# Block scatters moved from ScalarE's queue to SP's, and the loads of inverse blocks asked for at other places

## The chip, the cores and the metric

One Trainium2 chip, the program on 8 of its cores; each core computes 128 of the 1024 output rows and works alone, with no exchange between cores. The metric is the device time of the slowest core in microseconds.

## The reference, cut to what matters

A post-norm decoder block: a layer norm, then a mixer with two branches (causal pooling, and a gated DeltaNet over chunks of 64 tokens), merged by sigmoid gates, then a mixture of experts by product keys. The part around the change is the DeltaNet branch. For each chunk and head it solves a unit lower triangular system:

```python
qkv = jax.nn.silu(_causal_depthwise_conv(qkv.astype(f32), conv_w.astype(f32)))
...
a_mat = jnp.where(strict, jnp.einsum('nbhid,nbhjd->nbhij', kb, kc) * decay, 0.0)
rhs = jnp.concatenate([vc * bc[..., None], kb * jnp.exp(gcum)[..., None]], axis=-1)
sol = lax.linalg.triangular_solve(eye + a_mat, rhs, left_side=True, lower=True, unit_diagonal=True)
...
def step(state, inp):
    qd, kd, uu, ww, at, cd = inp
    v_new = uu - jnp.einsum('bhck,bhkv->bhcv', ww, state)
    out = jnp.einsum('bhck,bhkv->bhcv', qd, state) + jnp.einsum('bhij,bhjv->bhiv', at, v_new)
    state = state * cd[..., None, None] + jnp.einsum('bhck,bhcv->bhkv', kd, v_new)
    return state, out
...
merged = jax.nn.sigmoid(gate_pool) * y_a + jax.nn.sigmoid(gate_delta) * y_b
```

## The kernel before, in words

The work is a row of stages, each a phase with its own semaphores and an all-engine barrier at its end (L97, L100): every engine, SP too, must have run through its program of the stage before any starts the next. Within a stage each engine runs a program written out by hand, in order. A DMA is issued by SP or by ScalarE, which each own a queue; an engine whose queue is full is held in the issue.

**Keys stage** (`keys_values_phase`, 0 to 279 us in the trace with the layer norm ahead of it). 16 blocks of 128 output channels (8 of keys, 8 of values) for all 1040 tokens. TensorE multiplies block n with weights split in a high and a low part; ScalarE copies the sums out, VectorE convolves and ScalarE applies silu. Between the blocks the matrices A (17 chunks, 4 pairs of heads) are made and stored in DRAM (`a_skewed`) by ScalarE's queue. Their 16x16 diagonal blocks are gathered back by SP (L422), 5 DMAs for each of 4 pairs, and inverted by VectorE in 15 rounds (L649 and L650, each longer than the one before), spread over blocks by `rounds_at`: rounds 1 to 7 after block 10's convolution, 8 to 10 after block 11's, 11 and 12 after 12's, 13 and 14 after 13's, 15 after 14's. Each round raises the semaphore `rows`. The result is `z_blocks` (BZ in the code). SP has zeroed the DRAM tensor `z_skewed` early in the stage and, as its last work there, loads the first two weight blocks of the next stage.

**Own stage** (`own_phase`, 280 to 369 us). 20 blocks of 128 channels for the core's own 144 columns (4 pooling, 8 queries, 8 of z), 512 KB of weights each, in four buffers: SP asks for block n once TensorE is through with block n-4 (L365). TensorE works on block n when ScalarE has copied out block n-2 (semaphore `taken`). In between, ScalarE issues the scatter of the inverted blocks from `z_blocks` to `z_skewed`, two DMAs ahead of its work on each of blocks 1 to 10 (L882): for slot 0, four of 128 pieces, and for slots 1 to 4, sixteen of 512 pieces, each piece 64 bytes. Then come the merge gates: 8 pieces of 1 MB of weights, in three buffers. Pieces 0 to 2 are asked for with own blocks 8, 12 and 16; piece g from 3 on when VectorE has split piece g-3 (semaphore `g_lo`, L792). ScalarE casts a piece (L873), VectorE subtracts (L951), TensorE multiplies (L349 to L351), and after each second piece ScalarE takes a sigmoid (L919). SP's last work is to wait for all scatters and to load chunks 0 to 3 of A and of the inverted blocks (`load_inverse`, L1020 and L1021, two DMAs of 128 KB per chunk, each with 2 outer rows of 64 KB in DRAM):

```python
q = c % DELTA_RING
sp.dma_start(k["AN"][q][:], whole(io["a_skewed"], c)).then_inc(k["a_in"][q], 16)
sp.dma_start(k["ZT"][q][:], whole(io["z_skewed"], c)).then_inc(k["z_in"][q], 16)
```

**Delta stage** (`delta_phase`, 376 to 514 us). Chunk 0 alone, then pairs of chunks; an order written out by `delta_order` runs on all engines. GpSimd masks A (L1085) once chunk c's A is in; TensorE and VectorE join the 16x16 inverses to 32 and 64 and step the state. Four buffers (`DELTA_RING`): SP loads chunk c from 4 on when chunk c-4 is done with (L1068 to L1075). The mix stage and the experts stage follow.

## Time and profile before

| | us |
|---|---|
| median of 3 runs | 1002.01 (1000.69 to 1002.39) |
| profiled execution, own time | 999.7 |
| its span on the slowest core (core 5) | 998.0 |
| spans of the 8 cores | 986.2 to 998.0 |
| TensorE busy | 786.5 (79%) |
| VectorE busy | 571.4 (57%) |
| ScalarE busy | 259.9 (26%) |
| GpSimd busy | 281.4 (28%) |
| DMA, SP's queue | 62.76 MB, 28356 packets |
| DMA, ScalarE's queue | 2.79 MB, 17824 packets |
| DMA, GpSimd's queue | 134.23 MB, 18432 packets |

The span runs from the first to the last instruction of the core; the execution's own time is 1.7 us longer. Busy shares are means over stages with different limits, so they do not say what bounds a stage; rows of the timeline of one stage do. "SPq" and "ACTq" rows are DMA issues of SP and ScalarE: their duration is how long the engine was held by the issue and says nothing on when the data lands.

### The profile page before, as it was taken

The page shows a single profiled execution, that of the slowest core. Times are in us where ns is not written, and L with a number is a line of the kernel's source. Part 1 is how long each engine was busy: PE and PEld are TensorE (multiplying, and loading weights), DVE is VectorE, ACT ScalarE, POOL GpSimd, SP SyncE. Part 2 cuts the span into 40 slices and gives each one's busy share as a digit, 9 for nine tenths or more (in the row PEclk, how much of TensorE's full clock was granted, in tenths as well). Part 3 has the DMA queues.
Part 4 walks back from the last instruction along what each step waited for, and adds up shares of the span by engine and source line. Part 5 has one row for each costly group of instructions (what it writes and reads, how often), then busy time and mean ns, then how long its engine had stood idle before and what let it go on. Part 6 is the DMA issues. An engine that isn't in the chain of part 4 may idle for free. (4 is left out here: it accounts for less than half of the span.)

```text
span 998.0 us, 13513 instructions; the slowest of 8 cores (986.2 to 998.0 us)
## 1 busy us (share of the span) xinstructions
PE 786.5 (79%) x5154; PEld 563.5 (56%) x5154; DVE 571.4 (57%) x1247; ACT 259.9 (26%) x539; POOL 281.4 (28%) x290
## 2 busy tenths in 40 slices
PE   1699999999977867999979778866667676767766
PEld 1479888899976746888854575322223222323322
DVE  5934756568842535777742374664646465654444
ACT  3534343323241632323210114121212121211111
POOL 5520011100000006787700032433334323332310
PEclk9999999999988997999989789898887988787789
DMA  6163223332068630111559669999999999999995
GB/s 195 63 76 81 48 49 67 71 70 79 9 197 244 210 127 28 41 39 38 164 210 310 219 193 337 335 341 327 333 341 325 345 333 342 331 335 336 331 333 188
DMA packets 64675, 200.63 MB, mean 201 GB/s; under 512 B 31188, under 2 KB 37844, under 8 KB 46692
## 3 DMA queue, kind: packets, MB, share of 16 engines
q0 software_dynamic: 18432, 134.23, 39.8%
q1 hardware_dynamic: 28356, 62.76, 21.5%
q10 hardware_dynamic: 17824, 2.79, 1.6%
q8 instruction: 41, 0.67, 0.3%
q14 instruction: 22, 0.18, 0.1%
HBM read 194.21 MB, written 5.55 MB: 200 GB/s over the span
## 5 line engine op out<-in xcount | busy, mean ns | idle before, releaser
L1563 PE MATMUL peer_acc<-peer_rows,peer_diag 128*128 128x512 f32 x176 | 95.1, 701 | 39.2 <-ACT peer_diag L1603 39.2
L1563 PE MATMUL peer_acc<-kT,peer_diag 128*128 128x512 f32 x168 | 90.4, 687 | 38.1 <-ACT peer_diag L1603 38.1
L1563 PE MATMUL peer_acc<-vT,peer_diag 128*128 128x512 f32 x168 | 89.1, 679 | 32.2 <-ACT peer_diag L1603 32.2
L1563 PEld LDWEIGHTS peer_acc<-peer_rows,peer_diag 128*128 128x128 f32 x176 | 38.9, 227 | 95.1 <-issue 47.6
L1563 PEld LDWEIGHTS peer_acc<-kT,peer_diag 128*128 128x128 f32 x168 | 36.0, 221 | 90.8 <-ACT peer_diag L1603 48.0
L1655 DVE SCALAR_TENSOR_TENSOR peer_rows<-peer_rows,h_own 128x1024 f32<-128x1024 f32 x44 | 53.2, 1225 | 53.4 <-DMA peer_rows<-in_peer_uv,peer_idx 53.2
L1563 PEld LDWEIGHTS peer_acc<-vT,peer_diag 128*128 128x128 f32 x168 | 35.8, 219 | 83.5 <-issue 42.4
L1655 DVE SCALAR_TENSOR_TENSOR vT<-vT,h_own 128x1024 f32<-128x1024 f32 x42 | 51.1, 1227 | 53.6 <-DMA vT<-in_peer_uv,peer_idx 53.6
L535 PE MATMUL kv_m<-hT_hi,kv_wh 128*128 128x348 f32 x360 | 81.8, 335 | 0.0
L1598 ACT ACTIVATE peer_gelu<-peer_hid 128x4 f32<-128x4 f32 (+2 forms) x36 | 7.4, 205 | 278.2 <-DVE vT L1655 97.9
L1655 DVE SCALAR_TENSOR_TENSOR kT<-kT,h_own 128x1024 f32<-128x1024 f32 x42 | 51.1, 1225 | 49.0 <-DMA kT<-in_peer_uv,peer_idx 48.9
L535 PE MATMUL kv_m<-hT_hi,kv_wl 128*128 128x348 f32 x360 | 76.9, 322 | 0.0
L535 PE MATMUL kv_m<-hT_lo,kv_wh 128*128 128x348 f32 x360 | 76.7, 321 | 0.0
L1525 POOL DMA_INDIRECT peer_rows<-in_peer_uv,peer_idx x44 | 46.0, 1046 | 102.2 <-PE peer_acc L1563 84.2
L1085 POOL TENSOR_TENSOR delta_m<-an,const_between 128x512 f32<-128x512 f32 x34 | 42.5, 1271 | 98.1 <-POOLq L100 96.3
L1525 POOL DMA_INDIRECT vT<-in_peer_uv,peer_idx x42 | 45.0, 1072 | 80.5 <-PE peer_acc L1563 72.4
L1525 POOL DMA_INDIRECT kT<-in_peer_uv,peer_idx x42 | 43.6, 1038 | 79.3 <-PE peer_acc L1563 69.0
L631 DVE SCALAR_TENSOR_TENSOR conv<-kv_y,kv_taps,conv 128x1040 f32<-128x1040 f32 (+2 forms) x54 | 63.8, 1182 | 1.9
L535 PEld LDWEIGHTS kv_m<-hT_hi,kv_wh 128*128 128x128 f32 x360 | 60.8, 190 | 3.7
L535 PEld LDWEIGHTS kv_m<-hT_lo,kv_wh 128*128 128x128 f32 x360 | 60.9, 189 | 0.0
L535 PEld LDWEIGHTS kv_m<-hT_hi,kv_wl 128*128 128x128 f32 x360 | 60.8, 189 | 0.0
L1603 ACT ACTIVATE peer_diag<-const_ident,peer_act 128x128 f32<-128x128 f32 x128 | 41.9, 391 | 16.8 <-DVE peer_act L1664 10.5
(329 smaller groups left out, 1398.4 us busy)
## 6 DMA issues: line engine op xcount, KB each, us to landing
own_wg<-in_w_gates SPq DMA_DIRECT2D x8, 1024.0 KB, 6.7
w_kv<-in_w_kv SPq DMA_DIRECT2D x15, 512.0 KB, 4.5
w_own<-in_w_own SPq DMA_DIRECT2D x10, 512.0 KB, 5.6
own_w<-in_w_own SPq DMA_DIRECT2D x10, 512.0 KB, 6.1
kT<-in_x SPq DMA_DIRECT2D x8, 512.0 KB, 5.0
vT<-in_w_branches SPq DMA_DIRECT2D x1, 4096.0 KB, 21.9
mix_w_out<-in_w_out SPq DMA_DIRECT2D x1, 4096.0 KB
kT<-in_w_query SPq DMA_DIRECT2D x4, 1024.0 KB, 27.0
```

What stands on the lines that cost most here:

```text
L535: last = nc.tensor.matmul(M[u][:, c, 0:size_of(c)], w[:, b, :], k[h][:, b, BOUNDS[c]:BOUNDS[c + 1]], start=b == 0 and w is not wl and h == ...
L631: ins = stt(out=c, in0=y[:, j:j + size], scalar=taps[:, n, j:j + 1], in1=c, op0=ALU.mult, op1=ALU.add)
L1085: mul = lambda out, a, b: nc.gpsimd.tensor_tensor(out, a, b, ALU.mult)
L1525: nc.gpsimd.indirect_dma_start(ROWS[s % RING], None, io["peer_uv"], bass.IndirectOffsetOnAxis(ap=IDX[:, s:s + 1], axis=0)).then_inc(rows_i ...
L1563: last = nc.tensor.matmul(ACC[:, c, :], DIAG[s % DIAGS][:], ROWS[s % RING][:, D + c * 512:D + (c + 1) * 512], start=False, stop=s == SLOTS ...
L1598: nc.scalar.activation(GEL[:, mine.start:mine.stop], HID[:, mine.start:mine.stop], ACT.Gelu).then_inc(sig["gelu"], 1)
L1603: nc.scalar.activation(DIAG[s % DIAGS][:], k["ident"][:], ACT.Copy, scale=ACTV[:, s:s + 1]).then_inc(sig["diag"], 1)
L1655: stt(out=u, in0=u, scalar=1.0, in1=k["h1"][:], op0=ALU.mult, op1=ALU.mult, accum_out=HID[:, s:s + 1]).then_inc(sig["dot"], 1)
```

## The change

The last rounds of the inversion are done one block earlier (round 11 after block 11's convolution, 12 and 13 after 12's, 14 and 15 after 13's). The 20 scatters are issued by SP at the end of the keys stage, when round 15 is done, in place of ScalarE in the own stage. The semaphore that counts them is made outside the phases. In the own stage SP loads the A and inverse blocks of chunks 0 and 1 ahead of gate pieces 3 to 7; those of chunks 2 and 3 are loaded as SP's first work in the delta stage.

```diff
-    rounds_at = {10: range(1, 8), 11: range(8, 11), 12: range(11, 13), 13: range(13, 15), 14: range(15, BLK)}
+    rounds_at = {10: range(1, 8), 11: range(8, 12), 12: range(12, 14), 13: range(14, BLK)}
...
             for i in range(len(k["w_own"])):
                 load_block(sp, k, io, "w_own", i)
             sp.wait_ge(zeroed, 16)
+            sp.wait_ge(sig["rows"], BLK - 1)
+            for s in range(SLOTS_16):
+                for m in range(PAIRS):
+                    sp.dma_start(blocks_of(io["z_skewed"], s, m), lanes(BZ, s, m)).then_inc(k["z_stored"], 16)
...
-        cum, lnr, BZ = k["cum"], k["norm_sq"], k["z_blocks"]
+        cum, lnr = k["cum"], k["norm_sq"]
...
-        z_stored = ph.sem("z_stored")
...
+            sp.wait_ge(k["z_stored"], 16 * SLOTS_16 * PAIRS)
+            for c in range(2):
+                load_inverse(sp, k, io, c)
             for g in range(len(load_gates_at), PIECES_G):
                 load_gates(g)
-            sp.wait_ge(z_stored, 16 * SLOTS_16 * PAIRS)
-            for c in range(DELTA_RING):
-                load_inverse(sp, k, io, c)
...
             for n, kind in enumerate(OWN_KINDS):
-                if 1 <= n <= 2 * SLOTS_16:
-                    for m in (0, 1) if n % 2 else (2, 3):
-                        act.dma_start(blocks_of(io["z_skewed"], (n - 1) // 2, m), lanes(BZ, (n - 1) // 2, m)).then_inc(z_stored, 16)
                 act.wait_ge(sig["mm"], n + 1)
...
         @block.sync
         def _(sp):
+            for c in range(2, RING):
+                load_inverse(sp, k, io, c)
             for c in range(RING, N_CHUNKS):
...
+            k["z_stored"] = nc.alloc_semaphore("z_stored")
```

## Rows read from the trace of the kernel before

**Rows 1.** Windows, core 5: busy us of each engine, granted clock, DMA share, GB/s

```profile
core 5: us, PE busy (x) PEld busy (x) DVE busy (x) ACT busy (x) POOL busy (x), PEclk, DMA share, GB/s
...
264.00:270.00 6.00, 6.00 (x40) 6.00 (x39) 5.85 (x6) 1.10 (x3) 0.00 (x0) 1.00 0.00 1
282.00:302.00 20.00, 19.81 (x148) 19.43 (x147) 8.49 (x25) 6.85 (x18) 0.00 (x0) 0.91 0.94 269
302.00:309.00 7.00, 0.07 (x1) 0.10 (x1) 0.00 (x0) 0.28 (x1) 0.00 (x0) 0.78 1.02 335
368.00:376.00 8.00, 0.11 (x1) 0.00 (x0) 0.00 (x0) 0.60 (x1) 0.00 (x0) 0.68 0.14 45
384.00:386.00 2.00, 2.00 (x21) 1.88 (x22) 0.42 (x1) 0.00 (x0) 2.00 (x2) 0.50 0.00 0
```

**Rows 2.** Timeline of the own stage: start us, us, engine, line, operation, [idle before, releaser]

```profile
298.17 10.29 ACTq L882 DMA_DIRECT2D z_skewed<-z_blocks  x2
...
308.52 2.75 ACTq L882 DMA_DIRECT2D z_skewed<-z_blocks  x2
308.93 4.08 PE L837 MATMUL own_m<-hT_win,w_own 128*128 128x144 f32 x16 [7.12 <-ACT z L891]
...
330.56 2.23 PE L837 MATMUL own_m<-hT_win,w_own 128*128 128x144 f32 x16 [1.44 <-DMA w_own<-in_w_own]
...
335.52 2.23 PE L837 MATMUL own_m<-hT_win,own_w 128*128 128x144 f32 x16
```

**Rows 3.** Timeline from the last own blocks to the delta stage

```profile
326.36 0.33 SPq L365 DMA_DIRECT2D own_w<-in_w_own  x1
...
341.63 3.69 ACT L873 CAST own_ghi<-own_wg 128x2048 fp32r<-128x2048 f32 x2
...
343.56 4.49 DVE L951 TENSOR_TENSOR own_glo<-own_wg,own_ghi 128x2048 fp32r<-128x2048 f32 x2 [1.48 <-ACT own_ghi L873]
...
350.61 1.91 ACT L873 CAST own_ghi<-own_wg 128x2048 fp32r<-128x2048 f32 x1 [3.38 <-PE own_mg L351]
...
356.47 3.92 SPq L1020 DMA_DIRECT2D an<-a_skewed  x1
...
368.14 0.60 ACT L919 ACTIVATE merge_gates<-own_mg 128x512 f32<-128x512 f32 x1 [5.01 <-PE own_mg L351]
...
371.94 2.85 SPq L1021 DMA_DIRECT2D zt<-z_skewed  x1
376.03 2.50 POOL L1085 TENSOR_TENSOR delta_m<-an,const_between 128x512 f32<-128x512 f32 x2 [96.28 <-POOLq L100]
```

**Rows 4.** Timeline of the keys stage's end: VectorE, and SP's first issue of the own stage

```profile
242.46 1.23 DVE L622 TENSOR_TENSOR kv_wl<-w_kv,kv_wh 128x1024 fp32r<-128x1024 f32 x1 [1.87 <-ACT kv_wh L550]
...
249.10 0.78 DVE L650 TENSOR_REDUCE z_blocks<-room 128x55 f32<-128x605 f32 x1
...
259.65 1.03 DVE L649 TENSOR_TENSOR room<-z_blocks,kv_a_blocks 128x845 f32<-128x845 f32 x1
...
264.22 0.76 DVE L629 TENSOR_SCALAR conv<-kv_y,kv_taps 128x1040 f32<-128x1040 f32 x1
...
270.27 1.33 DVE L650 TENSOR_REDUCE z_blocks<-room 128x75 f32<-128x1125 f32 x1
...
279.65 0.33 SPq L365 DMA_DIRECT2D own_w<-in_w_own  x1
```

**Rows 5.** Gathers of the 16x16 blocks of one pair: SP's issues, and their window

```profile
183.56 2.60 SPq L422 DMA_DIRECT2D kv_a_blocks<-a_skewed  x5
...
183.50:187.00 3.50, 1.84 (x10) 1.29 (x10) 1.20 (x1) 2.25 (x3) 3.27 (x3) 1.00 0.60 139
```

**Rows 6.** Timeline of the delta stage's start

```profile
376.05 1.09 PE L1133 MATMUL delta_bx<-const_ident,kT 128*128 128x128 f32 x4 [7.94 <-PEq L100]
...
383.73 3.72 POOL L1085 TENSOR_TENSOR delta_m<-an,const_between 128x512 f32<-128x512 f32 x3
...
388.38 0.66 PE L1133 MATMUL delta_bx<-const_ident,kT 128*128 128x128 f32 x4
...
399.01 3.74 POOL L1085 TENSOR_TENSOR delta_m<-an,const_between 128x512 f32<-128x512 f32 x3
```

## The prediction

> **What bounds the kernel now.** The page's table of 40 slices shows stages in a row, with no core waiting for another; the chain that ended last only reaches the experts stage. Both edits lie between 264 and 384 us, and whatever ends sooner there lets every later stage start sooner, so I read that stretch alone, on the slowest core: windows first, then the timeline. Three things are to be seen.
>
> First, TensorE stands still from 302 to 309 us, in the middle of the own stage, while the DMA engines are full [rows 1]. The timeline gives the cause: ScalarE's queue spends 10.29 us on two issues of scatters and 2.75 us on two more, TensorE waits 7.12 us for ScalarE's copy, and its next block then takes 4.08 us in place of 2.23 us at the lower clock [rows 2]. The sixteen large scatters have 512 pieces of 64 bytes each; a queue that is full holds its engine.
>
> Second, ScalarE's last gate sigmoid ends at 368.74, but the delta stage starts only at 376.03, 7.3 us later. In between SP alone works: its last load of an inverse block is issued until 374.79 [rows 3]. These loads come 2.85 us apart, at 0.14 of the DMA engines, 45 GB/s [rows 1, 3]: 0.14 of 16 is two engines, over which 128 KB go at 23 GB/s each. DMA work ends at 384.0 [rows 1]; eight loads at 2.85 us reach back from there to 361.2, when the last gate piece was in. So they waited behind it in their queue, and when SP was released at 374.79 some 9.2 us of work, or 3.2 loads, was still queued. That is how much the queue holds on these two engines.
>
> Third, the DMA engines have nothing to do at the end of the keys stage: share 0.00 from 264 to 270 [rows 1].
>
> **The change, part by part.** All on the profiled execution: span 998.0 us, its own time 999.7 us, which is 2.3 us under the median of the three runs shown.
>
> Rounds moved: round 11 is two instructions of 0.78 us, 1.6 us in all, into a gap of 1.87 us ahead of the next block's split; the next block's rounds have more room. Block 13 then carries rounds 14 and 15. Round 13 took 2.1 us there (2 x 1.03 with gaps) and round 15 takes 2.7 us, so block 14's convolution, at 264.22 now, starts 0.6 us late, and the last round ends at 264.8 [rows 4]. After block 14 VectorE goes straight on: 2.7 - 0.6 = 2.1 us at most are gained, but ScalarE must still do block 14's silu and the copy of block 15, which leaves about 0.4 us. Ends: 0 and 2.1. I take 0.4.
>
> Scatters on SP: 20 issues from 264.8. Nearest rows: the gathers of the same pieces, five issues in 2.60 us, all landed within a window of 3.5 us at 0.60 of the engines [rows 5]. Four such sets: 10.4 us to issue, at most 14 us to land. SP reaches the barrier at about 275, at the latest at 279 if the queue made it wait for landings; the own stage's first issue was at 279.65 [rows 4]. The cover is the tail of the keys stage; nothing behind SP is needed ahead of that barrier. Cost 0. The upper end is the second rival.
>
> Scatters gone from ScalarE: 7.12 + (4.08 - 2.23) = 8.97 us [rows 2]. What is late next is the weights: TensorE already waits 1.44 us for one block [rows 2]. From 279.65 until the last block, 18 x 0.52 + 3 x 1.05 + 0.3 = 12.9 MB have to come. At 269 GB/s, the rate of 282 to 302 with scatters among them [rows 1], that is 48 us: the last block is in at 327.6 and TensorE is done at 329.9. Without the stall it would be 337.75 - 8.97 = 328.8. So 1.0 us is lost to DMA at this rate, none at the 335 GB/s of the next window [rows 1]; a worse order of arrival might lose 3. I take 8.97 - 1.0 = 8.0; ends 6 and 9.
>
> Inverse loads ahead of the late gate pieces: four loads of chunks 0 and 1 go onto SP's queue right behind the last weight block, issued at 326.36 [rows 3] (call that T; it moves 8 us earlier). They start at about T + 6.5 and keep the two engines for 4 x 2.85 = 11.4 us. SP is held until the fourth fits the queue, (4 - 3.2) x 2.85 = 2.3 us after the start: T + 8.8. Gate piece 3 could be issued at T + 4.9 before; now it is issued at T + 9 and has its share on the two busy engines. The trace has shown loads waiting behind a gate piece there; taken the same way the other way round, piece 3 is in at T + 6.5 + 11.4 + 2.7 = T + 20.6. ScalarE's cast of it began in the middle of the pair that starts at 341.63, at about T + 17.1: 3.5 us late. But VectorE's split of piece 3 ended at 348.05 and TensorE did not finish piece 2 until 350.61 [rows 3], a slack of 2.6 us. I take 1.0 us; ends 0 (later loads pass the waiting ones) and 4 (no slack, a weight block that lands late). The Trainium skill's page "DMA: Bandwidth & Descriptors", section "Queues, rings and completion order", says that each DMA engine consumes its descriptors in ring order; by that the full 3.5 us of lateness is there, and 0 would be out. Piece 4, behind it, is in at T + 23.3, and its cast began at 350.61, T + 24.25: 0.9 us to spare.
>
> The wait at the boundary: SP ends with gate piece 7. The delta stage starts one barrier after the sigmoid: last issue to first instruction was 376.03 - 374.79 = 1.24 us, so 368.74 + 1.24 = 369.98 in place of 376.03 [rows 3]: 6.05 us. Ends 5 and 6.4.
>
> Chunks 2 and 3 asked for within the delta stage: from its start (call it S), chunk 2's first block is in at about S + 5, its second at S + 8, chunk 3's at S + 11 and S + 13.5. GpSimd took chunk 2's in the triple that starts at S + 7.7, and chunk 4's at S + 23 [rows 6]; chunk 4's loads, behind those of 3, end near S + 19. Cost 0; upper end 2. What is late next is chunk 4, with 4 us of room.
>
> Clock: TensorE's first works in the delta stage ran at the lower clock, transposes at 1.09 us against 0.66 us later [rows 6]; the granted clock fell during the idle stretch [rows 1]. Nine such works in the first chunk's chain at 0.43 us: up to 3.9 us. With 2 us of idle in place of 8 the clock may stay up, but that stretch is sparse. Ends 0 and 3.9; I take 1.5, the row in between being unknown.
>
> Sum: 0.4 + 8.0 + 6.05 + 1.5 - 1.0 = 14.95 us, say 15. The profiled execution would be 984.7; against the median of 1002.0 I forecast **987.0 us**. My own range for this case is 982 to 992.
>
> **The rivals.** A bound of 0.2% (2 us) is about what a measurement of this kernel can tell from no change.
>
> Half of it is lost again. DMA becomes the bound of the own stage (6 instead of 8), piece 3 costs 4, the clock falls again (0): 0.4 + 6 + 6.05 - 4 = 8.5, or 993.5. For it: DMA shares of 0.94 and 1.02 with the stall still there [rows 1], and a wait for weights already. Against it: the 12.9 MB fit even at the lowest rate seen, and piece 3 has slack. 0.17.
>
> More than that. Clock stays up everywhere, no wait for weights, piece 3 for nothing: 0.4 + 9 + 6.05 + 3.9 = 19.4, or 982.6. Chance 0.08.
>
> Slower: SP is still scattering when the keys stage ends, and the barrier waits for it. A scatter of 64-byte pieces into DRAM may drain far slower than a gather of them. If it goes as in ScalarE's stall, (10.29 + 2.75)/4 = 3.3 us each [rows 2], with six in the queue, ten are waited for: 264.8 + 4 + 33 = 302, 22 us after 279.65. Less the 15 gained: 1009. It decides from 15 us over that barrier on, so from some 30 us for the burst. The Trainium skill's "DMA: Bandwidth & Descriptors", section "Specifications", says that below 512 bytes a transfer does a read-modify-write; by that stores would be dearer than the gathers I priced them by. Against it: ScalarE's stall came with DMA share 1.02 from weights, and here the engines are empty. 0.04.
>
> The change gives nothing: the stages after delta take it up, or a wait for weights takes the full place of the stall. The own stage's blocks come 2.5 us apart when TensorE does not wait, 0.52 MB each, 210 GB/s, so only the gate pieces press. 1001 to 1003. 0.04.
>
> **How the numbers follow.** Forecast 0.67, half lost 0.17, more 0.08, nothing 0.04, slower 0.04. Faster 0.92, within 0.2% 0.04, slower 0.04. The range takes in the forecast's own, nearly all of the better case and most of the half-lost one: 981.5 to 995.5, leaving out about 0.15.
>
> **What would show each step.** Right: no ScalarE issue of scatters in the own stage and no idle of 7 us on TensorE; twenty SP issues in 10 us before 276; delta's first instruction within 1.5 us of the sigmoid; the cast of piece 3 some 3 us after TensorE could use it at the earliest, with TensorE hardly later; first transposes of delta at 0.66. Wrong: SP's scatters reaching past the end of the keys stage; waits for own weights of over 3 us in sum; TensorE idle over 4 us ahead of piece 3; GpSimd waiting for chunk 2 or 4 in the delta stage.

## The result, and the profile after

The kernel after takes 992.5 us (median of four executions, 989.6 to 1000.0) beside 1001.4 us for the kernel before on the same chip, 8.9 us less. The ratio, taken without the one execution (1000.0 us) that fell in the chip's slower state, is 0.989 with a 95% interval from 0.985 to 0.994: 10.8 us less, and anything from 6.5 to 15 is within the interval. The forecast was 15 us less, at 987.0; which of its terms came true is read from the stages below, as the times alone are too coarse for it. The profiled execution took 989.6 us against 999.7 before, which is 10.1 us less; its slowest core is core 5 again, with a span of 987.7 us in place of 998.0.

The six pieces of that span, taken from the timelines of both kernels at the same instructions, on each of the eight cores (us; SP's first load of the own stage, TensorE's last block, ScalarE's last sigmoid, GpSimd's first instruction of the delta stage, SP's first load of the mix stage behind it):

| stretch | before, cores 0 to 7 | after, cores 0 to 7 |
|---|---|---|
| up to the own stage | 274.4 to 279.7, mean 277.6 | 270.2 to 277.4, mean 273.9 |
| own blocks | 54.7 to 59.4, mean 57.0 | 47.6 to 49.9 on cores 1, 2, 3, 6, 7; 53.2, 53.4, 53.7 on 0, 4, 5 |
| last block to last sigmoid | 29.5 to 31.0, mean 30.8 | 34.3 to 36.3, mean 35.4 |
| sigmoid to delta stage | 6.9 to 8.5, mean 7.4 | 0.90 |
| delta stage | 138.7 to 141.9 | 138.3 to 141.0; 147.3 and 147.1 on cores 4, 5 |
| the rest | 478.4 to 483.1 | 476.3 to 484.7 |

The first and the last stretch differ by 3 us and more from one profile to the next, also between kernels that have them alike, so nothing is read from them. In the middle, two gains (own blocks, boundary) and one loss (gate pieces, 4.6 us) are seen on all cores; cores 4 and 5 show a second loss, in the delta stage. They ran at a lower clock, of which the last section tells. On cores 1, 2, 3, 6 and 7, whose own blocks are short, the means of the four middle stretches fall by 8.2, rise by 5.1, fall by 6.7 and fall by 0.1: 9.9 us less in all. On core 5, which sets the profiled time, they come to 0.7 us more (4.4 and 6.4 less, 3.3 and 8.2 more), and its 10.3 us less are those of the first and last stretch, 6.8 and 4.2. So that the profiled gain is close to the sum of the parts is chance.

SP's timeline of core 5 in the kernel after, from the scatters to the gate pieces (start us, us, queue, line, operation, count). It answers to [rows 3, 4]:

```profile
258.55 10.54 SPq L442 DMA_DIRECT2D z_skewed<-z_blocks  x20
272.85 0.35 SPq L365 DMA_DIRECT2D own_w<-in_w_own  x1
...
312.47 2.69 SPq L365 DMA_DIRECT2D own_w<-in_w_own  x2
315.20 0.59 SPq L1020 DMA_DIRECT2D an<-a_skewed  x1
315.84 0.56 SPq L1021 DMA_DIRECT2D zt<-z_skewed  x1
316.44 4.34 SPq L1020 DMA_DIRECT2D an<-a_skewed  x1
320.83 2.84 SPq L1021 DMA_DIRECT2D zt<-z_skewed  x1
323.71 10.89 SPq L795 DMA_DIRECT2D own_wg<-in_w_gates  x3
```

The twenty scatters take 10.5 us to issue and are through at 269.1, before the stage ends (the DMA share of the core is 0.58 from 266 to 270 and 0.02 from 270 to 272, so they have landed by then too); the own stage's first load follows the keys stage's last silu (271.96) by 0.9 us, as before. The last weight block is issued at about 314.8 (T in the prediction); SP is free again at 323.7, T + 8.9: the third and fourth inverse loads hold it for 4.34 and 2.84 us, where the first two took 0.59 and 0.56.

The gate pieces and the delta stage's start on core 5, all engines ([idle before, and who ended it]); they answer to [rows 3, 6]:

```profile
334.30 0.55 PE L349 MATMUL own_mg<-own_ghi,own_h_hi 128*128 128x512 f32 x1 [1.43 <-DVE own_glo L951]
...
335.51 1.91 ACT L876 CAST own_ghi<-own_wg 128x2048 fp32r<-128x2048 f32 x1 [3.59 <-DMA own_wg<-in_w_gates]
...
339.80 0.55 PE L349 MATMUL own_mg<-own_ghi,own_h_hi 128*128 128x512 f32 x1 [2.06 <-DVE own_glo L951]
...
360.23 0.60 ACT L919 ACTIVATE merge_gates<-own_mg 128x512 f32<-128x512 f32 x1 [5.37 <-PE own_mg L351]
...
361.73 2.49 POOL L1087 TENSOR_TENSOR delta_m<-an,const_between 128x512 f32<-128x512 f32 x2 [88.77 <-POOLq L100]
361.75 0.72 PE L1135 MATMUL delta_bx<-const_ident,kT 128*128 128x128 f32 x4 [1.55 <-PEq L100]
361.88 2.11 DVE L1244 MEMSET delta_x<- 128x512 f32 x4 [5.18 <-PEq L100]
...
364.02 0.69 DVE L1263 TENSOR_TENSOR delta_v_weighted<-delta_bt,ub 128x512 f32<-128x512 f32 x1
...
364.82 1.12 PE L1130 MATMUL delta_bt<-zt,delta_m 128*64 128x64 f32 x16 [1.82 <-DVE delta_v_weighted L1263]
```

Four things are to be seen. ScalarE waits 3.59 us for the landing of gate piece 3, a wait that the kernel before did not have, and casts it at T + 20.7. TensorE then stands 2.06 us for VectorE's split of it. The delta stage starts 0.90 us after the sigmoid's end. And its first transposes run at 0.72 us in place of 1.09 [rows 6], but the first product of the padded blocks starts 3.07 us after the first transpose, behind VectorE's four memsets and its first product, and takes 1.12 us on this core. In the kernel before it starts as long after the transposes (376.05 in [rows 6]):

```profile
379.12 1.12 PE L1128 MATMUL delta_bt<-zt,delta_m 128*64 128x64 f32 x16 [1.13 <-issue]
```

The same stretch on core 3, whose own blocks ran at the full clock, shows the loss whole, and at its end the first product at the full clock too. Its T is 311.8:

```profile
329.82 0.50 PE L349 MATMUL own_mg<-own_ghi,own_h_hi 128*128 128x512 f32 x1 [2.69 <-DVE own_glo L951]
...
332.47 0.39 PE L351 MATMUL own_mg<-own_ghi,own_h_lo 128*128 128x512 f32 x1
332.79 1.90 ACT L876 CAST own_ghi<-own_wg 128x2048 fp32r<-128x2048 f32 x1 [5.35 <-DMA own_wg<-in_w_gates]
...
334.72 2.29 DVE L951 TENSOR_TENSOR own_glo<-own_wg,own_ghi 128x2048 fp32r<-128x2048 f32 x1 [4.96 <-ACT own_ghi L876]
...
337.07 0.80 PE L349 MATMUL own_mg<-own_ghi,own_h_hi 128*128 128x512 f32 x1 [4.21 <-DVE own_glo L951]
337.66 0.63 PE L350 MATMUL own_mg<-own_glo,own_h_hi 128*128 128x512 f32 x1
...
361.71 0.69 PE L1130 MATMUL delta_bt<-zt,delta_m 128*64 128x64 f32 x16 [2.01 <-DVE delta_v_weighted L1263]
```

TensorE takes twelve products for a piece. Here it does piece 2 from 329.82 to 332.9, 3.0 us, and stands for 4.21 us. ScalarE's cast of piece 3, at T + 21.0, is 5.35 us late, not 3.59. In the kernel before, pieces 2 and 3 were one unbroken run; on core 5 it began so (TensorE's timeline):

```profile
345.90 0.50 PE L349 MATMUL own_mg<-own_ghi,own_h_hi 128*128 128x512 f32 x1 [2.66 <-DVE own_glo L951]
...
347.39 0.63 PE L351 MATMUL own_mg<-own_ghi,own_h_lo 128*128 128x512 f32 x1
...
350.36 0.39 PE L349 MATMUL own_mg<-own_ghi,own_h_hi 128*128 128x512 f32 x1
```

Piece 2 took its twelve products from 345.90 to 350.5, 4.6 us: seven of them at 0.63 us, the lower clock. The slack that the prediction read from 350.61 was 1.7 us longer than at the full clock, because TensorE was slow there.

### The profile page after: what moved, and what is told of

It reads as the page before. It is cut to its first block and busy times, and to the rows that moved or that the text cites. A ratio compares the mean times of both kernels' runs of the same rounds, so it can differ in the third digit from the quotient of the medians.

```text
span 987.7 us, 13513 instructions; the slowest of 8 cores (974.6 to 987.7 us)
## 1 busy us (share of the span) xinstructions
PE 800.4 (81%) x5154; PEld 575.4 (58%) x5154; DVE 573.9 (58%) x1247; ACT 259.7 (26%) x539; POOL 290.8 (29%) x290
## 3 DMA queue, kind: packets, MB, share of 16 engines
q10 hardware_dynamic: 8832, 2.23, 1.0%
## 5 line engine op out<-in xcount | busy, mean ns | idle before, releaser
L1565 PE MATMUL peer_acc<-peer_rows,peer_diag 128*128 128x512 f32 x176 | 94.5, 698 | 37.4 <-ACT peer_diag L1605 37.4
L1565 PE MATMUL peer_acc<-vT,peer_diag 128*128 128x512 f32 x168 | 89.5, 681 | 34.3 <-ACT peer_diag L1605 34.1
L1565 PEld LDWEIGHTS peer_acc<-peer_rows,peer_diag 128*128 128x128 f32 x176 | 38.6, 225 | 93.1 <-issue 47.1
L1565 PEld LDWEIGHTS peer_acc<-kT,peer_diag 128*128 128x128 f32 x168 | 36.2, 223 | 94.0 <-ACT peer_diag L1605 50.8
L1527 POOL DMA_INDIRECT peer_rows<-in_peer_uv,peer_idx x44 | 47.1, 1070 | 101.5 <-PE peer_acc L1565 84.7
L1527 POOL DMA_INDIRECT kT<-in_peer_uv,peer_idx x42 | 47.1, 1122 | 73.7 <-PE peer_acc L1565 71.3
L1605 ACT ACTIVATE peer_diag<-const_ident,peer_act 128x128 f32<-128x128 f32 x128 | 41.6, 392 | 11.2 <-DVE peer_act L1666 10.8
```

Source lines behind the costliest of these rows:

```text
L1527: nc.gpsimd.indirect_dma_start(ROWS[s % RING], None, io["peer_uv"], bass.IndirectOffsetOnAxis(ap=IDX[:, s:s + 1], axis=0)).then_inc(rows_i ...
L1565: last = nc.tensor.matmul(ACC[:, c, :], DIAG[s % DIAGS][:], ROWS[s % RING][:, D + c * 512:D + (c + 1) * 512], start=False, stop=s == SLOTS ...
L1605: nc.scalar.activation(DIAG[s % DIAGS][:], k["ident"][:], ACT.Copy, scale=ACTV[:, s:s + 1]).then_inc(sig["diag"], 1)
```

## The experiments

Kernels of one group ran on one chip and share the runs of the kernel before (1004.1 us median on the first chip, 1001.3 on the second, 1002.3 on the third). Each ratio is against these, with its 95% interval. "Gates" below is the stretch from the last own block to the last sigmoid.

**Two theories at the start.** Theory A: each half of the change gives its own gain (scatters about 8 us, boundary about 6.4), and the order of SP's queue costs about 4.5 us, because inverse blocks ahead of piece 3 keep two DMA engines busy. Theory B: the loss comes from elsewhere, from the scatters' new place, from SP being held, or from the clock.

### First group: the halves alone, and two ways to take the loss out

**Scatters only.** The kernel after, with the loads as before:

```diff
+            for g in range(len(load_gates_at), PIECES_G):
+                load_gates(g)
             sp.wait_ge(k["z_stored"], 16 * SLOTS_16 * PAIRS)
-            for c in range(2):
+            for c in range(DELTA_RING):
                 load_inverse(sp, k, io, c)
-            for g in range(len(load_gates_at), PIECES_G):
-                load_gates(g)
...
-            for c in range(2, RING):
-                load_inverse(sp, k, io, c)
```

> Only the scatters and the rounds are moved; all eight loads of chunks 0 to 3 stay behind the gate pieces, as before. Theory A (two effects that add up: scatters off ScalarE are worth 8 us in the 20 own blocks; loads ahead of piece 3 cost the gate pieces 4 to 5 us and save 6.4 us at the boundary): own blocks 48.6 us where TensorE runs at full clock (before 54.7 to 59.4), gate pieces 31 us (before 31, changed 35.4), boundary 7.3 us, total 8 us under before, ratio 0.992. Theory B (the gate pieces take longer because the own blocks end sooner and the DMA engines are behind, whatever the place of the loads): gate pieces 35 us, total 4 us under before.

Measured: 996.1 us, ratio 0.993 (0.991 to 0.996). Own blocks 48.0 to 50.7 us, mean 49.3; gates 29.4 to 31.0; boundary 6.7 to 8.1. SP's timeline on core 5, where the last sigmoid ends at 350.79:

```profile
351.86 2.85 SPq L1020 DMA_DIRECT2D an<-a_skewed  x1
354.75 2.85 SPq L1021 DMA_DIRECT2D zt<-z_skewed  x1
```

The scatters' move gives 57.0 - 49.3 = 7.7 us in its stage and costs the gate pieces nothing; the wait at the boundary stands as before.

**Loads only.** The kernel before, with its loads put as in the change:

```diff
+            sp.wait_ge(z_stored, 16 * SLOTS_16 * PAIRS)
+            for c in range(2):
+                load_inverse(sp, k, io, c)
             for g in range(len(load_gates_at), PIECES_G):
                 load_gates(g)
-            sp.wait_ge(z_stored, 16 * SLOTS_16 * PAIRS)
-            for c in range(DELTA_RING):
-                load_inverse(sp, k, io, c)
...
+            for c in range(2, RING):
+                load_inverse(sp, k, io, c)
```

> Only the loads are moved, the scatters stay on ScalarE in the own stage. Theory A: own blocks as before (54.7 to 59.4 us), gate pieces 35.4 us, boundary 0.9 us, total 2 us under before, ratio 0.998. Theory B: gate pieces 31 us, boundary 0.9, total 6.4 us under before, ratio 0.9935.

Measured: 1000.8 us, ratio 0.998 (0.995 to 1.001). Boundary 0.88 us on all cores, own blocks 53.8 to 61.0, and gates 30.9 to 37.4, mean 34.0. So this half wins 6.5 us at the boundary and gives 3.3 of them back ahead of it, with the scatters still where they were. The loss goes with the loads. It is nil on core 3 (gates 30.9 us), where TensorE waited 1.95 us for a weight block and so needed piece 3 later.

**Gate pieces first.** The kernel after, with the wait and the four inverse loads behind gate piece 7:

```diff
+            for g in range(len(load_gates_at), PIECES_G):
+                load_gates(g)
             sp.wait_ge(k["z_stored"], 16 * SLOTS_16 * PAIRS)
             for c in range(2):
                 load_inverse(sp, k, io, c)
-            for g in range(len(load_gates_at), PIECES_G):
-                load_gates(g)
```

> The changed kernel with the loads of chunks 0 and 1 put behind the last gate piece; chunks 2 and 3 stay in the delta stage. Theory A: gate pieces 31 us, SP done with its four issues about 8 us after piece 7, which is ahead of the last sigmoid, so boundary 0.9 us; total 4 to 5 us under the changed kernel, 15 under before, ratio 0.985. Theory B: gate pieces 35 us and no gain on the changed kernel, ratio 0.989. If chunk 1's blocks come late in the delta stage, delta is longer than 140 us by up to 2 us.

Measured: 988.6 us, ratio 0.986 (0.983 to 0.989). Gates 29.4 to 32.2, mean 30.6; boundary 0.90; own blocks 48.3 to 51.3; delta 138.3 to 141.0. ScalarE on core 3 casts pieces 2 and 3 in one go, with no wait for a landing:

```profile
325.68 3.69 ACT L876 CAST own_ghi<-own_wg 128x2048 fp32r<-128x2048 f32 x2
```

and SP is done well before the sigmoid at 352.12, with four inverse loads behind the pieces in place of eight:

```profile
316.70 22.32 SPq L795 DMA_DIRECT2D own_wg<-in_w_gates  x5
...
340.58 4.02 SPq L1020 DMA_DIRECT2D an<-a_skewed  x1
344.64 2.81 SPq L1021 DMA_DIRECT2D zt<-z_skewed  x1
```

In the stages the order alone cost the 4.6 us (gates 30.6 us for 35.4), and it bought nothing: behind the gate pieces four loads are done before the last sigmoid, where the eight of the kernel before were not.

**Split loads.** The kernel after with its order, but each inverse load issued as two halves whose outer dimension is 64 rows in place of one whose outer dimension is 2:

```diff
-    sp.dma_start(k["AN"][q][:], ...).then_inc(k["a_in"][q], 16)
-    sp.dma_start(k["ZT"][q][:], ...).then_inc(k["z_in"][q], 16)
+    for t, src, done in (("AN", "a_skewed", "a_in"), ("ZT", "z_skewed", "z_in")):
+        for e in range(2):
+            sp.dma_start(k[t][q][e * CHUNK:(e + 1) * CHUNK, :], half_of(io[src], c, e)).then_inc(k[done][q], 16)
```

> The changed kernel with each load of 128 KB cut in two of 64 partitions by 1 KB, so that each has an outer dimension of 64 in DRAM. Theory A with the cause in the two engines: each load goes over 16 engines and is in within 1 us of work, SP's eight issues for chunks 0 and 1 take about 4 us with no hold, piece 3 is not late, gate pieces 31 us, boundary 0.9, total 4 to 5 us under the changed kernel, ratio 0.985. If what delays piece 3 is SP's time in the issues and not the engines, gate pieces stay at 35 us.

Measured: 989.9 us, ratio 0.987 (0.983 to 0.990). Gates 29.4 to 31.0, mean 30.2; boundary 0.90. SP on core 3:

```profile
322.60 1.08 SPq L1027 DMA_DIRECT2D an<-a_skewed  x2
...
326.22 1.20 SPq L1027 DMA_DIRECT2D zt<-z_skewed  x2
327.47 22.09 SPq L800 DMA_DIRECT2D own_wg<-in_w_gates  x5
```

The eight halves leave SP in 4.9 us where the four whole loads took 8.5, and though they are ahead of piece 3, as in the change, it is in time. So it is neither the place in SP's program nor the bytes. This run takes away two things at once, the load on two engines and 3.6 us for which SP was held, and the landing of piece 3 tells them apart. On core 3 of the kernel after, it took 12.2 us from issue to landing:

```profile
L795 SPq DMA_DIRECT2D own_wg<-in_w_gates x1: 2823/2823/2823, 320.6 to 320.6; - x1
...
DMA to landing us min/median/max: 12.2/12.2/12.2
```

With gate pieces first, the same piece took 5.0 us on that core. Issued at T + 8.8 and landing 5.0 us later, it would have been in at T + 13.8, ahead of its use at T + 15.6 (below): the hold alone would have cost nothing. What made it late are the two engines on which the whole loads lie, as a gate piece has a share on each of them. The Trainium skill's page "DMA: Bandwidth & Descriptors", section "Why a DMA increments its semaphore by 16 and not by 1", says that a transfer goes over the largest number of engines, up to 16, that divides its slowest dimensions. By that rule an outer dimension of 2 gives two engines; the trace agrees (0.14 of the engines, 45 GB/s [rows 1]), and so does this run.

### Second group: dose, rounds and clock

**Piece 3 first, then the inverse loads, then pieces 4 to 7.**

```diff
+            load_gates(len(load_gates_at))
             sp.wait_ge(k["z_stored"], 16 * SLOTS_16 * PAIRS)
             for c in range(2):
                 load_inverse(sp, k, io, c)
-            for g in range(len(load_gates_at), PIECES_G):
+            for g in range(len(load_gates_at) + 1, PIECES_G):
                 load_gates(g)
```

> The changed kernel with gate piece 3 asked for ahead of the four loads of chunks 0 and 1; pieces 4 to 7 stay behind them. Theory A (a gate piece waits in its queue for the loads on the two busy engines): piece 3 is in by T + 10 (T is the issue of the last own weight block), its cast is not late (at T + 17); the loads start at about T + 9 and end at T + 20.5, piece 4 is in at T + 23, within 1 us of its use; gate pieces 31 to 32 us, 4 us under the changed kernel, ratio to before 0.986. If it is the DMA or ScalarE in general that is behind, gate pieces stay at 35 us.

Measured: 991.1 us, ratio 0.990 (0.987 to 0.994), gates 32.6 to 36.3, mean 34.6. The expectation missed. ScalarE on core 4:

```profile
332.62 3.69 ACT L877 CAST own_ghi<-own_wg 128x2048 fp32r<-128x2048 f32 x2
...
343.40 1.90 ACT L877 CAST own_ghi<-own_wg 128x2048 fp32r<-128x2048 f32 x1 [5.19 <-DMA own_wg<-in_w_gates]
```

Pieces 2 and 3 are cast together again, and the wait is now at piece 4, 5.19 us long, of which the last 3.4 are in the way: with the scatters only moved, ScalarE casts piece 4 at T + 21.2 where the clock is full, and here at T + 24.5. The expectation had it landing at T + 23, which is not far off, but took its use to be at T + 24.25, a time of core 5 before, behind a wait for weights and a stretch at the lower clock. Ahead of piece 4 the four loads cost about what they cost ahead of piece 3, 4.0 us against gate pieces first. The prediction's 0.9 us "to spare" for piece 4 was read from the same row, and no reserve either.

**Four chunks ahead.** All eight inverse loads ahead of piece 3, none in the delta stage's start:

```diff
-            for c in range(2):
+            for c in range(DELTA_RING):
                 load_inverse(sp, k, io, c)
...
-            for c in range(2, RING):
-                load_inverse(sp, k, io, c)
```

> The suspected cost doubled: the changed kernel with the loads of all four chunks ahead of gate piece 3, none as first work of the delta stage. Theory A: the two engines are busy for 8 x 2.85 = 22.8 us from T + 6.5, piece 3 is in at T + 32 in place of T + 20.6, and all of this is in the open: gate pieces 35.4 + 11 = 46 to 47 us, 11 us over the changed kernel, ratio to before 1.00. If the loads were not what gate piece 3 waits for, no more than 2 us are added.

Measured: 1001.3 us, ratio 1.001 (0.998 to 1.003), gates 46.6 to 47.1, boundary 0.90. On core 4:

```profile
354.97 1.90 ACT L876 CAST own_ghi<-own_wg 128x2048 fp32r<-128x2048 f32 x1 [16.50 <-DMA own_wg<-in_w_gates]
```

Four loads more make gates 46.8 - 35.4 = 11.4 us longer, which is 4 x 2.85: once piece 3 waits, each further load costs its whole duration. The page "DMA: Bandwidth & Descriptors" of the Trainium skill, section "Queues, rings and completion order", has each DMA engine take its descriptors in ring order; this run (11.4 us more for four loads more ahead of the piece) and the one with gate pieces first (no wait with none ahead) agree.

**Old rounds.** The kernel after with the rounds of the kernel before:

```diff
-    rounds_at = {10: range(1, 8), 11: range(8, 12), 12: range(12, 14), 13: range(14, BLK)}
+    rounds_at = {10: range(1, 8), 11: range(8, 11), 12: range(11, 13), 13: range(13, 15), 14: range(15, BLK)}
```

> The changed kernel with the rounds of the inversion where they were (15 after block 14), so that SP's 20 scatters begin some 7 us later. The burst took 10.5 us in the changed kernel and was over 3 us ahead of the keys stage's end; now it ends 3 to 4 us behind it. Theory A: own stage starts 3 to 4 us late and the first own weight blocks stand behind landing scatters, so the kernel is 4 us slower than the changed one, ratio to before 0.993. If the earlier rounds are worth nothing: same as the changed kernel, 0.989.

Measured: 993.9 us, ratio 0.993 (0.991 to 0.996). SP's timeline on core 7, where the last silu ends at 281.19:

```profile
274.13 10.47 SPq L442 DMA_DIRECT2D z_skewed<-z_blocks  x20
285.60 0.35 SPq L365 DMA_DIRECT2D own_w<-in_w_own  x1
```

and ScalarE's first instruction of the own stage:

```profile
285.61 1.28 ACT L878 ACT_TABLE_LOAD   x1 [4.42 <-PEq L100]
```

The burst starts 7 us ahead of the stage's end in place of 13.4, runs over it, and the barrier waits: the own stage starts 3.9 to 4.7 us after the last silu in place of 0.9. So in the stages the moved rounds are what keeps the scatters free; the times of whole runs, 0.993 here and 0.989 for the kernel after, have intervals that overlap. The prediction priced that edit at 0.4 us for itself; its worth is the cover that it gives to the burst.

**Warm.** The kernel with gate pieces first, and idle products on TensorE in the first chunk of the delta stage, into a PSUM tile that is written later anyway:

```diff
+            def spin(times):
+                for _ in range(times):
+                    mm(UP[:, 0, :], k["ident"][:], k["KT"][:, 0].rearrange("p h t -> p (h t)"), start=True, stop=True)
...
+                    if c == 0:
+                        spin(3)
```

and likewise `spin(1)` behind the two padded products and the first join of chunk 0: six in all, one fewer than the expectation says.

> The kernel with the loads behind the gate pieces (gates first), and seven extra 128x512 matmuls on TensorE in chunk 0 of the delta stage, behind its own works there, into a bank whose content is overwritten later. They test the clock term: the granted clock fell to one half about 2.5 us into the delta stage in every run so far, though the boundary had shrunk to 0.9 us. If the idle between the works of chunk 0 makes it fall, the matmuls of chunk 0 stay at 0.69 us in place of 1.12 and the stage is 2 to 3 us shorter (137 for 139.5); if the clock falls anyway, the extra work delays the chain and the stage is as long or 1 us longer.

Measured: 987.8 us, ratio 0.987 (0.983 to 0.991). The products of chunk 0 take 0.69 us in place of 1.12; delta is 137.8 to 138.3 us on five cores, 140.0 on one, 142.6 and 143.4 on two, mean 139.5, no less than the 139.3 with gate pieces first. Up to SP's load of `kT`, some 110 us into the stage, the effect is clean: 109.1 us on all eight cores, against 109.4 to 110.9, mean 110.1, with gate pieces first. So the clock in chunk 0 is worth 1.0 us at that point, though the idle products delay the first product to 3.59 us after the stage's start; it does not show in the whole stage, nor in the intervals of whole runs. The change got a part of it: 109.9 us on its six cores without the low clock of the last section, against 110.2 before. On four of those six the first product ran at 0.69 us, as on core 3 above, and the granted clock fell to one half behind it, 3.7 to 4.4 us into the stage; on the other two it fell within that product. (In the kernel before it had fallen ahead of the stage, so the expectation's "2.5 us in every run so far" does not hold.)

### Third group: repeats, and all parts together

**Warm, and the memsets moved.** As the last, with one idle product at first, and VectorE's four memsets put behind its first product:

```diff
-            for t in (*X1, *X2):
-                nc.vector.memset(t[:], 0.0).then_inc(sig["x_zero"], 1)
-            dve.wait_ge(sig["x_zero"], 4)
...
+                    if c == 0:
+                        for t in (*X1, *X2):
+                            nc.vector.memset(t[:], 0.0).then_inc(sig["x_zero"], 1)
+                        dve.wait_ge(sig["x_zero"], 4)
```

> Loads behind the gate pieces and extra matmuls in chunk 0 as in the run before, with two more edits: one extra matmul in place of three behind the first transposes, and VectorE's four memsets of the join buffers (2.1 us) behind its first product instead of ahead of it. Theory: the memsets, and not TensorE's transposes, set the start of chunk 0's first join (3.1 us after the stage's start at either clock), which is one reason why a higher clock gave nothing; the first join now starts 1.9 to 2.0 us after it, the second one waits for the memsets, so 1 us is won: delta stage 137.3 us for 138.3. If the clock needs the extra work, one matmul may not hold it and the joins are back at 1.12 us: then 139 us. Total 982 to 985 on a chip where the changed kernel takes 991.

Measured: 995.0 us, ratio 0.993 (0.989 to 0.997): the time missed its expectation. The timeline of core 3:

```profile
354.14 0.63 PE L1135 MATMUL delta_bx<-const_ident,kT 128*128 128x128 f32 x4 [1.55 <-PEq L100]
...
355.99 2.11 DVE L1273 MEMSET delta_x<- 128x512 f32 x4
356.04 0.69 PE L1130 MATMUL delta_bt<-zt,delta_m 128*64 128x64 f32 x16
...
359.19 0.69 PE L1130 MATMUL delta_bx<-delta_t,delta_x 128*64 128x64 f32 x16 [1.41 <-DVE delta_x L1260]
```

The first product now comes 1.9 us after the start in place of 3.07, which shows that the memsets, 2.11 us of VectorE, were what it waited for; but 1.41 us of that go again at the next product, which needs the zeroed tiles. Up to the load of `kT` the stage took 108.9 us on the four cores at the full clock, 0.2 less than with idle products alone. The whole stage took 137.9 us on core 3. On cores 0, 1, 4 and 5 of the same profile it took 148.1 to 149.8, at the clock told of below.

**The kernel after, unaltered**, and **gate pieces first, unaltered**, side by side on this third chip:

> The changed kernel once more, unaltered, as the control of this set on this chip: ratio to before 0.989, gate pieces 35.4 us, boundary 0.9, delta 139.7 where the clock is full.

> The kernel with the loads of chunks 0 and 1 behind the gate pieces once more, against the changed kernel of the same set: 4.5 us under it, ratio to before 0.985. If its gate pieces are at 30.6 us and the time is not under the changed kernel's, the gate pieces are not what counts.

Measured: 993.0 us, ratio 0.990 (0.986 to 0.994), and 992.7 us, ratio 0.993 (0.989 to 0.997). The 4.5 us did not show: this comparison is inconclusive. The profile of the first has all eight cores at a clock of 0.81 in these stages, as its windows on core 0 show (us, busy us and count of each engine, granted clock, DMA share, GB/s):

```profile
290.00:300.00 10.00, 10.00 (x70) 9.76 (x68) 3.91 (x9) 3.38 (x10) 0.00 (x0) 0.81 0.90 307
400.00:420.00 20.00, 19.89 (x282) 17.42 (x280) 13.55 (x33) 5.22 (x12) 14.97 (x15) 0.81 0.10 32
```

Its own blocks take 52.2 to 54.9 us, gates 31.4 to 34.1, delta 146.4 to 150.4. At this clock TensorE's blocks behind T are longer and it is later done with piece 1, so that ScalarE would cast piece 3 only at T + 18.1 (cores 6 and 7 of the second, where gates take 30.6 us); here it casts it at T + 19.1 to T + 20.6. So the order costs 0.8 to 3.5 us instead of 4.6. The profile of the second has six cores at the full clock (own blocks 47.6 to 50.8, gates 29.9 to 31.0, delta 138.8 to 141.3) and two, 6 and 7, that are not (53.8 and 54.1, 30.6, 146.7 and 147.8), and those two set its time. Over all runs on this chip, the median span of the cores whose mean clock over the run was above 0.907 is 975.2 us for the kernel after and 971.3 us for gate pieces first, 3.9 us apart; but 60 of 96 and 63 of 104 core spans were not among these, and one such core is enough to set an execution's time. The bound was chosen when the runs were known, and in these traces a core's clock also falls where TensorE waits, so this is a hint and no measurement.

**All together**: gate pieces first, split loads, idle products and moved memsets.

> The candidate for the fastest: loads behind the gate pieces, each cut in two of 64 partitions over all DMA engines, extra matmuls and memsets as in the first of this set. The cut takes SP's hold away (four issues in 8 us become eight in 4 us), which is off the path here, so it is worth 0 to 0.5 us: ratio to before 0.980 to 0.983.

Measured: 992.5 us, ratio 0.993 (0.990 to 0.997). Not shown to be faster than anything beside it. On cores with the clock above 0.907 the median span is 970.9 us, no different from gate pieces first (971.3). Split loads and gate pieces first take out the same loss, so nothing was to be expected from the two together.

The best ratio of these is that of gate pieces first: 0.986 on the first chip, and 0.987 with idle products on the second. The kernel after had 0.989 in its own measurement. But in the one comparison side by side, on the third chip, it had 0.990 and gate pieces first 0.993. So that this order is faster is shown in the gate pieces of the profiles (30.6 us for 35.4), not in the time of whole runs.

## Why the prediction was right and where it was wrong

The side, the range and the two main mechanisms held; the size was 10.8 us where 15 was forecast, and the part that made most of the difference is the slack counted for gate piece 3. Step by step:

- **Scatters on SP at no cost: held.** 20 issues in 10.5 us (10.4 forecast), done ahead of the stage's end. But only with the moved rounds: without them the barrier waits 3.0 to 3.8 us more, which the prediction did not price. The slower rival named this wait, but its price per scatter was wrong: 0.53 us, not 3.3. So it bears out that the stall of 10.29 us on ScalarE [rows 2] had to do with the weights that filled the engines then. The Trainium skill's page "DMA: Bandwidth & Descriptors", section "Specifications", says that below 512 bytes a transfer does a read-modify-write, by which the scatters might have been dearer than the gathers [rows 5]; at 10.54 us for 20 issues against 2.60 us for five, they were issued at the same rate.
- **Own blocks, 8.0 us: held as a mean.** 7.7 us in the run that has this half alone, 8.2 us on the five cores 1, 2, 3, 6 and 7 in the profile after. The stall differs from core to core before (own blocks 54.7 to 59.4 us), so the gain does too, from 4.7 to 10.7 us on the cores at the full clock. TensorE's waits for weights sum to 1.4 to 2.1 us on those five and to 3.24 us on core 0, over the 3 us that the prediction named as a sign of being wrong. (The bytes to come are 12.8 MB by its own terms, not 12.9; that shifts its estimate by 0.3 us.)
- **Boundary, 6.05 us: held.** 6.4 us on core 5, 6.5 us as a mean of all.
- **Gate piece 3, 1.0 us: wrong, 4.6 us.** When it lands was right: SP free at T + 8.9 (T + 8.8 forecast), cast at T + 20.1 to T + 21.1 on the eight cores (T + 20.6 forecast). The step that failed is the other side of the subtraction, when the piece is needed: "about T + 17.1: 3.5 us late", and above all "TensorE did not finish piece 2 until 350.61 [rows 3], a slack of 2.6 us". Both were read on core 5 of the kernel before, where TensorE had just waited 1.44 us for a weight block [rows 2] and then ran piece 2 at the lower clock, 0.63 us a product. Where it has no such wait, the cast of piece 3 begins at T + 15.6 (cores 1, 2 and 6 before, seven of eight cores with gate pieces first), and at the full clock piece 2 takes 3.0 us, which leaves a slack of 0.9. So in the kernel after piece 3 is 5.3 to 5.5 us late on cores 1, 3, 6 and 7, 4.4 and 4.7 on cores 0 and 2. On core 3, 5.35 - 0.9 = 4.4 us are left, and TensorE stood for 4.21. That core 5 shows a wait of 3.59 us, the forecast 3.5, is luck: at its clock of 0.81 ScalarE would have waited for TensorE until T + 18.1 in any case (cores 6 and 7 of gate pieces first on the third chip), so the piece was 2.6 us late there. The stretch at the lower clock is not saved either: on core 3 it comes behind that wait, over piece 3, and costs 2.2 us where it cost 1.5 over piece 2 before. That the pairs are broken, so that piece 7 comes alone, costs next to nothing: the pair 5 and 6 takes 7.4 us from start to start, as pairs did before. The prediction's own sign of being wrong, TensorE idle over 4 us ahead of piece 3, shows on cores 3 and 7 (4.21 and 4.33 us). The loss is over the upper end of 4 that it kept for "no slack".
- **Clock in the delta stage, 1.5 us: mis-sized, some 0.3.** The first transposes did run at the higher clock, as hoped. But the first product waits for VectorE, whose four memsets stand at its head, so the chain starts 3.07 us in as before, and the clock fell again before that product or right behind it. Nor would nine works at 0.43 us each have made 3.9 us: with idle products, which keep the clock through chunk 0, the gain is 1.0 us over gate pieces first, 110 us into the stage.
- **Chunks 2 and 3 asked for in the delta stage at no cost: held.** No wait of GpSimd for a load shows in the first 30 us of the stage on any core, and on the six cores without the 0.81 clock the stage takes 138.3 to 141.0 us against 138.7 to 141.9.
- **Rounds, 0.4 us: not measurable** against the 3 us by which the keys stage's end moves between profiles.

With the two terms as measured, the sum is 0.4 + 8.0 + 6.4 - 4.6 + 0.3 = 10.5 us; 10.8 were measured, with an interval of 6.5 to 15, and 9.9 on the five cores in the profile. This is nearly the rival "half of it is lost again", of which piece 3's price came true and the clock nearly, and the weights' did not.

The own blocks of core 0 (53.2 us) are explained by its rows. Against core 1 (48.7 us) TensorE stands 1.9 us more, and is busy 2.6 us longer, in blocks at the lower clock: the block behind its longest wait took 3.63 us in place of 2.23, as one did in the kernel before [rows 2].

```profile
312.42 3.63 PE L840 MATMUL own_m<-hT_win,w_own 128*128 128x144 f32 x16 [2.22 <-DMA w_own<-in_w_own]
```

What stays open: why the clock falls in the gate pieces behind the idle of 2.7 us ahead of piece 2 on some cores and not on others, though that idle is the same.

## What to carry to other kernels

A slack read from a trace is only as good as the speed of the engine that makes it: before counting "A ends 2.6 us before B needs it", look whether B's engine ran at its lower clock or behind another wait, and price the slack again without it, or read it on a core that had neither. Loads that sat on two DMA engines delayed the gate piece queued behind them here, and once it was late each further one added its whole 2.85 us; so put such loads behind the urgent ones, or split them so that they spread. And when a burst is moved into a gap, ask what made the gap: here a small edit to VectorE's order, whose own gain could not be measured, decided whether the burst was free.

## What the runs showed that was not expected

Besides the full clock and one half of it, cores ran whole stages at a granted clock of 0.81, with TensorE busy throughout. In the kernel after these were cores 4 and 5, while cores 6 and 7 of the same die had the full clock in these stages, but for short stretches at its half. Windows of core 5:

```profile
280.00:290.00 10.00, 10.00 (x70) 10.00 (x70) 4.64 (x15) 3.83 (x9) 0.00 (x0) 0.81 0.82 251
...
400.00:420.00 20.00, 19.89 (x299) 17.63 (x299) 14.01 (x34) 4.75 (x11) 14.76 (x14) 0.81 0.10 29
440.00:460.00 20.00, 19.50 (x364) 17.51 (x361) 16.20 (x40) 5.69 (x15) 14.23 (x14) 0.98 0.13 39
```

and of core 3, in the same profile:

```profile
280.00:290.00 10.00, 10.00 (x85) 10.00 (x84) 5.54 (x18) 3.69 (x9) 0.00 (x0) 1.00 0.87 302
...
400.00:420.00 20.00, 19.30 (x362) 17.33 (x362) 16.26 (x40) 6.02 (x15) 14.87 (x14) 1.00 0.13 42
```

TensorE is full in both and does 70 instructions against 85 in the same 10 us. It makes own blocks 5 us longer (2.65 us against 2.23 us a block) and the delta stage 7 to 8 us, and it ended near 442 us on both cores of the pair: 2 us at 0.81 and 18 at 1.00 give the 0.98 of the last row of core 5. It is not of the change, as far as mean clocks tell (0.897 and 0.895 over the whole span on cores 4 and 5 here): on the third chip the kernel before had a mean clock below 0.907 in 212 of 280 core spans, on the first in 12 of 136. A mean of a window must not be taken for this level. Core 6 of the kernel before has 0.90 from 280 to 290 and 0.70 from 300 to 310, but these mix the full clock and its half, which followed TensorE's idle stretches:

```profile
282.00:299.00 17.00, 14.70 (x120) 14.48 (x119) 5.55 (x18) 4.20 (x11) 0.00 (x0) 1.00 1.00 274
299.00:306.00 7.00, 5.85 (x26) 5.81 (x27) 2.86 (x7) 2.61 (x8) 0.00 (x0) 0.51 0.95 225
```

What sets the level of 0.81 off no run here shows. It matters for the reading: on core 5 of the profile after, the gain of 8 us in the own stage looks like 4.4, and the delta stage seems to lose 8. Who compares only the slowest cores would look for a fault in the delta loads that isn't there. A core's stages are compared only where the granted clock of both windows is the same.
